# Residual sum on GpSimd, row scale on VectorE out of PSUM, output stores on the SyncE queue

### Which function is being tuned?

```python
def reference(x, pre_g, post_g, w_in, ln_g, ln_b, w_s, b_s, w_f, b_f, w_out):   # x: (32, 2048, 1024) float32
    h = rms_norm(x, pre_g)
    p = h @ w_in
    u_a, v_a, g_a, z_b, g_b = split(p)                   # 512 columns each
    a = spatial_gating(gelu(u_a), gelu(v_a), w_s, b_s, ln_g, ln_b) * silu(g_a)
    b = fourier_mix(z_b, w_f, b_f) * silu(g_b)           # real part of a 2-D DFT per group, then a linear map
    y = concat([a, b]) @ w_out
    return x + rms_norm(y, post_g)                       # the part that the diff touches
```

### Which lines change?

Per output chunk, VectorE now does one operation for each PSUM half, y times the row factor times post_g, into `ot`; GpSimd adds `ot` and the residual in place; SyncE issues the store, at the place of "wb" in the list. Residual loads from chunk 6 on are issued three chunks ahead instead of five.

```diff
@@ -113,8 +113,8 @@
             yield ("wf", 16 * b + p)
             if p >= 1:
                 yield ("wb", 16 * b + p - 1)
-                if p + 5 < 16:
-                    yield ("xr", 16 * b + p + 5)
+                if 3 <= p < 13:
+                    yield ("xr", 16 * b + p + 3)
 
             if p < 12 and p % 4 < 2:
                 q = p // 4 + 1
@@ -407,6 +407,10 @@
                     else:
                         d._wait_ge(mm["gate"], 16 * b + 12 + 4 * (s - 4))
                     d.then_inc(ld_xr[s], 16)
+                elif kind == "wb":
+                    b, p = divmod(o, 16)
+                    s, i = p % N_XR, out_chunk(p)
+                    h.dma_start(out=out_h[b, i * 128:(i + 1) * 128, :], in_=xr[s])._wait_ge(fin_done, o + 1).then_inc(st_out[s], 16)
 
         @block.tensor
         def _(h):
@@ -799,24 +803,18 @@
                     sg = quarter(sgb, g, q)
                     h.scalar_tensor_tensor(out=sg, in0=pM[bank[kind, o, 0]][:].rearrange("p (k c) -> p k c", k=2), scalar=bfc[:, g:g + 1], in1=sg,
                                            op0=ALU.add, op1=ALU.mult)._wait_ge(mm["B"], o + 1).then_inc(bo_done, 1)
-                elif kind == "wf":
-                    b, i = divmod(o, 16)
+                elif kind == "wb":
                     if o == 0:
                         h.wait_ge(ld_pg, 16)
-                    if i == 0:
-                        h.wait_ge(mm["AO"], 5 * b + 5)
+                    if o % 16 == 0:
+                        h.wait_ge(mm["AO"], 5 * (o // 16) + 5)
                     if o >= 2:
                         h.wait_ge(fin_done, o - 1)
+                    h.wait_ge(ry_done, o + 1)
                     for dh in range(2):
                         cs = slice(dh * 512, (dh + 1) * 512)
-                        h.tensor_tensor(out=ot[o % 2][:, cs], in0=pM[bank[kind, o, dh]][:], in1=postg[:, cs], op=ALU.mult
-                                        )._wait_ge(sqy_done, 2 * o + dh + 1).then_inc(yg_done, 1)
-                elif kind == "wb":
-                    s = o % 16 % N_XR
-                    h.wait_ge(yg_done, 2 * o + 2)
-                    h.wait_ge(ry_done, o + 1)
-                    h.scalar_tensor_tensor(out=xr[s], in0=ot[o % 2], scalar=col(RY, 1, o), in1=xr[s], op0=ALU.mult, op1=ALU.add
-                                           )._wait_ge(ld_xr[s], 16 * (xr_count(o) + 1)).then_inc(fin_done, 1)
+                        h.scalar_tensor_tensor(out=ot[o % 2][:, cs], in0=pM[bank["wf", o, dh]][:], scalar=col(RY, 1, o), in1=postg[:, cs], op0=ALU.mult, op1=ALU.mult
+                                               )._wait_ge(sqy_done, 2 * o + dh + 1).then_inc(yg_done, 1)
 
         @block.gpsimd
         def _(h):
@@ -855,9 +853,9 @@
                         h.wait_ge(fin_done, o - 7)
                     h.tensor_tensor(out=col(RY, 1, o), in0=col(TY, 1, o), in1=c_mh, op=ALU.pow)._wait_ge(ty_done, o + 1).then_inc(ry_done, 1)
                 elif kind == "wb":
-                    b, p = divmod(o, 16)
-                    s, i = p % N_XR, out_chunk(p)
-                    h.dma_start(out=out_h[b, i * 128:(i + 1) * 128, :], in_=xr[s])._wait_ge(fin_done, o + 1).then_inc(st_out[s], 16)
+                    s = o % 16 % N_XR
+                    h.wait_ge(ld_xr[s], 16 * (xr_count(o) + 1))
+                    h.tensor_tensor(out=xr[s], in0=ot[o % 2], in1=xr[s], op=ALU.add)._wait_ge(yg_done, 2 * o + 2).then_inc(fin_done, 1)
             for s in range(N_XR):
                 h.wait_ge(st_out[s], 16 * XR_PER_BATCH[s] * NB)
     return nc
```

### Where does the old version spend its time?

How to read it: one execution, slowest core, us unless ns; L and a number is a source line. 1 busy time by engine, 2 the same in 40 slices (tenths; PEclk the granted TensorE clock), 3 DMA queues, 4 the chain that set the end, 5 groups by cost and what they waited for, 6 DMA issues and landing times.

```text
span 930.7 us, 13140 instructions; the slowest of 8 cores (921.2 to 930.7 us)
## 1 busy us (share of the span) xinstructions
PE 826.2 (89%) x4304; PEld 415.7 (45%) x4304; DVE 572.4 (61%) x860; ACT 373.8 (40%) x761; POOL 263.2 (28%) x520
## 2 busy tenths in 40 slices
PE   0596999689997999979999899988999799989994
PEld 0253544354443554444444454554444345554441
DVE  0645566469873545658884555548885455548884
ACT  2141538332344455532333555442332564532331
POOL 0022223203442223312442324221343332311342
PEclk9997999799999899999999899999999899999997
DMA  8977766331796531512687324503489425004385
GB/s 253 309 213 230 202 204 160 135 108 52 246 264 236 181 112 71 182 30 107 207 280 281 137 82 145 164 18 137 125 283 316 140 88 181 1 1 136 119 286 184
DMA packets 45058, 153.71 MB, mean 165 GB/s; under 512 B 5536, under 2 KB 5696, under 8 KB 44864
## 3 DMA queue, kind: packets, MB, share of 16 engines
q1 hardware_dynamic: 35776, 119.31, 42.0%
q0 software_dynamic: 9216, 33.56, 9.1%
HBM read 119.26 MB, written 33.55 MB: 164 GB/s over the span
## 4 chain that ended last, share of the span: by engine, by line
PE 68%; issue 13%; DVE 7%; POOL 5%; ACT 2%; DMA 2%; SPq 1%; ACTq 0%; POOLq 0%; DVEq 0%
PE p_M L434 26%; PE p_M L555 24%; PE p_M L474 7%; PE p_M L432 6%; DVE s_H L707 2%; DMA s_he<-w_in 2%; POOL s_stt L842 2%; PE p_M L538 1%; PE p_M L517 1%; ACT s_xs L574 1%; POOL s_gu L847 1%; PE p_M L449 1%; PE p_M L524 1%; POOL s_stt L831 1%; DVE s_sgb L800 1%
## 5 line engine op out<-in xcount | busy, mean ns | idle before, releaser
L434 PE MATMUL p_M<-s_H,s_wi 128*128 128x512 bf16 x1536 | 353.3, 386 | 28.5 <-DVE s_H L707 23.6
L434 PEld LDWEIGHTS p_M<-s_H,s_wi 128*128 128x128 bf16 x1536 | 150.8, 99 | 219.2 <-DVE s_H L707 25.3
L847 POOL TENSOR_TENSOR s_gu<-s_gu,s_sga 128x512 bf16<-128x512 bf16 x64 | 73.5, 1151 | 250.1 <-ACT s_sga L619 250.1
L652 ACT ACTIVATE s_gv<-p_M 128x512 f32<-128x512 f32 x128 | 75.2, 593 | 165.4 <-PE p_M L555 165.4
L555 PE MATMUL p_M<-s_wo,s_gu 128*128 128x512 bf16 x512 | 121.0, 379 | 5.1 <-DVE s_sgb L800 5.1
L555 PE MATMUL p_M<-s_wo,s_sgb 128*128 128x512 bf16 x512 | 120.9, 379 | 0.0
L432 PE MATMUL p_M<-s_wi,s_H 128*128 128x512 bf16 x512 | 115.7, 385 | 5.9 <-DVE s_H L707 4.8
L707 DVE TENSOR_TENSOR s_H<-s_xt,p_M 128x1024 bf16<-128x1024 f32 x64 | 74.1, 1217 | 73.9 <-PE p_M L449 73.9
L812 DVE TENSOR_TENSOR s_zt<-p_M,s_postg 128x512 f32<-128x512 f32 x128 | 82.4, 685 | 37.7 <-ACT s_gv L652 36.0
L574 ACT ACTIVATE s_xs<-s_xs 128x1024 f32<-128x1024 f32 x62 | 65.3, 1054 | 58.6 <-DMA s_xs<-x 58.1
L750 DVE SCALAR_TENSOR_TENSOR p_M<-p_M,s_cols,s_cst 128x512 f32<-128x512 f32 x64 | 48.0, 751 | 57.9 <-PE p_M L491 57.8
(11 more groups left out here) (86 smaller groups left out, 860.2 us busy)
## 6 DMA issues: line engine op xcount, KB each, us to landing
s_xt<-xT SPq DMA_DIRECT2D x64, 512.0 KB, 6.6
s_xs<-x SPq DMA_DIRECT2D x62, 512.0 KB, 6.8
s_he<-x SPq DMA_DIRECT2D x24, 512.0 KB, 5.5
s_ho<-x SPq DMA_DIRECT2D x24, 512.0 KB, 6.9
out<-s_he POOLq DMA_DIRECT2D x24, 512.0 KB, 5.8
out<-s_ho POOLq DMA_DIRECT2D x24, 512.0 KB, 6.6
s_vn<-x SPq DMA_DIRECT2D x18, 512.0 KB, 6.7
out<-s_vn POOLq DMA_DIRECT2D x16, 512.0 KB, 6.3
```

Source lines behind the costliest of these rows:

```text
L434: m = h.matmul(pm[:].rearrange("p (a c) -> p a c", a=2), lhsT=wi[:, k, c0 + 128 * j:c0 + 128 * (j + 1)], rhs=halves(Hn[:, k, :]), start=k ...
L652: h.activation(out=gv[j % 2][:], in_=pM[bank[kind, o, dh]][:], func=AF.Square, scale=1.0 / 32.0, accum_out=col(SSY, 2, o, dh))._wait_ge(mm ...
L847: h.tensor_tensor(out=gus, in0=gus, in1=sga[o % 2][:], op=ALU.mult)._wait_ge(sga_done, o + 1).then_inc(gm_done, 1)
```

### How fast was the old version?

| | us |
|---|---|
| median of 3 runs | 934.69 (934.19 to 935.21) |
| profiled execution, its own time | 932.24 |
| span of its profile, slowest core | 930.7 (all cores 921.2 to 930.7) |
| TensorE busy | 826.2 (89%) |
| VectorE busy | 572.4 (61%) |
| ScalarE busy | 373.8 (40%) |
| GpSimd busy | 263.2 (28%) |
| DMA, mean rate over the span | 165 GB/s |
| the 16 matmuls of one output chunk, in the chain of waits | 3.45 |
| the three small GpSimd operations of one chunk's row factor, first start to last end | 1.08 (274.54 to 275.62) |

### Faster or slower?

The edit cost 1.4% of the run time.

The kernel after takes 948.21 us (median of 4 runs, 944.51 to 950.35), the one before 934.95 us (934.19 to 936.73): a ratio of 1.0135, 95% interval 1.0098 to 1.0172. It is slower by about 13 us (1.35%).

What follows compares the result with a forecast made beforehand. The prediction took TensorE to bound the output stage, with VectorE hidden behind it. It summed 934.7 + 13 (three seams between batches) + 1.7 (end of the program) to about 949 us, range 940 to 962 us.

Steps and rivals of the forecast that it cites:

- Nothing to win in the output stage: Output stage, once per batch: TensorE is busy nearly throughout and hides the relieved VectorE, so no gain, provided GpSimd keeps up.
- GpSimd keeps up: Output stage, per chunk: sum 2.3 us plus the root's small operations 1.1 us, 3.4 us against TensorE's 3.45 us or more.
- The loads of the next batch start behind the last sum: Seams between batches: xT and x loads wait in SyncE's queue until near 283.7 us; x near 295 instead of 290.6 us.
- The delay passes one to one: Three seams between batches: TensorE is already stalled there, so x's delay costs 4.3 us each, 13 us in all.
- The end loses 2.7 us by the later sum: End of program: 2.7 us added by the later sum, perhaps 1 us saved by the other store queue; 1.7 us net.
- The strongest way to no loss: Seams: transfer queues without early xT loads deliver x near 291 us, stall does not grow, 934 us; within 0.2%: chance 0.05.

### Why was the prediction right, and where its sizes were off?

The main cause of the loss: the change puts stores that wait for the residual sums into the SyncE queue, in front of the xT and x loads of the next batch, and that queue is in order. The kernel before, with nothing but a wait for a batch's last sum ahead of those loads, took 944.90 us against 933.31 us; the changed kernel, with those loads moved ahead of its last four stores, took 932.71 us against 948.21 us. Each against the kernel before as it was measured beside it, that is a ratio of 0.9984 instead of 1.0135. The loss comes with the hold on the loads and goes with it.

- *Nothing to win in the output stage, as TensorE bounds it and hides VectorE.* Right: VectorE was freed of 68 us, and the four stages went from 232.1 to 234.1 us. The prediction had zero; the 2.0 us, 0.5 us a stage, most likely come from PSUM. The VectorE operation that gives a chunk's two banks back has moved one step down the list, from "wf" to "wb", and stands behind the two bias products of the Fourier part there. At the third chunk, which gets the banks of the first, TensorE waits. First output stage of the kernel after, timeline:

```profile
222.89 1.40 DVE L804 SCALAR_TENSOR_TENSOR s_sgb<-p_M,s_cols,s_sgb 128x512 bf16<-128x512 f32 x2
...
224.20 1.40 DVE L816 SCALAR_TENSOR_TENSOR s_zt<-p_M,s_stt,s_postg 128x512 f32<-128x512 f32 x2
224.81 0.60 PE L542 MATMUL p_M<-s_T,s_WB 128*128 128x512 bf16 x2
...
225.75 1.89 PE L559 MATMUL p_M<-s_wo,s_gu 128*128 128x512 bf16 x8 [0.34 <-ACT s_gv L656]
```

  VectorE is done with the first chunk at 225.60 us (224.20 + 1.40) and the third begins at 225.75 us. The releaser in the brackets, ScalarE's square, is not the one: the square of the first chunk had long been done. This wait accounts for 0.34 of the 0.5 us. The reading is from the trace and the program's bank order; no run tested it.
- *GpSimd keeps up, at an estimated 2.3 us for the sum and 3.4 us a chunk.* Right: the sum took 2.35 us. In float32 it takes per element about what the bfloat16 product of 512 elements took (1024 elements in 2355 ns, 512 in 1151 ns). The Trainium skill, GPSIMD Engine Reference, section 3.1, has 4497 ns for a float32 add of 2048 elements; half of it is an estimated 2.25 us, and the trace is close to that. Had the stores stayed on GpSimd, the engine would not have kept up: that kernel took 966.13 us.
- *The loads of the next batch start behind the last sum, near 283.7 us, and x is there near 295 us instead of 290.6 us.* Right in mechanism: 283.5 us and 295.9 us at the first seam of the slowest core. The loads were taken too fast: from the end of the last sum to x 11.3 us were predicted and 12.8 us measured (283.08 to 295.88). 3.5 MB at 326 GB/s had been taken; the window showed 280 GB/s. Why it was less was not tested.
- *The delay passes one to one, 4.3 us a seam, 13 us in all.* This is the step that was off, and in three ways. Measured were 16.7 us between the stages, 5.6 us a seam, by the medians over the cores; the parts are known as means, which add up to 6.1 us a seam. First, the delay was larger: counted from the last w_out matmul, x was first squared 7.8 us later (12.5 to 20.2 us, mean of eight cores and three seams). Second, it did not pass one to one: TensorE's stall at v (its matmuls for v wait until ScalarE has got past the squares of x) grew by 6.6 us (1.0 to 7.6), but its second wait, for the row factors that are made from x, shrank by 1.8 us (4.1 to 2.3), so that 4.8 us were left. Third, the clock was left out: the same matmuls took 1.3 us a seam longer, with TensorE at the 1.2 GHz level for 6.1 us a seam more. That 4.8 us lies so near 4.3 us is luck.
- *The end loses 2.7 us by the later sum and gains perhaps 1 us by the other store queue, net 1.7 us lost.* This term was wrong in sign: 3.5 us were gained. The later sum was right (2.6 us: from the last matmul to the end of the last sum 4.4 us before, 7.1 us after), but stores issued by SyncE save 6.1 us there, as the kernel before with the stores moved alone shows (13.7 to 7.6 us from the last matmul to the end). Of these, 5.2 us are one instruction of GpSimd at the end of the program, named DRAIN: 5.29 us where GpSimd issued the stores, 0.05 us where it issued none; the prediction did not have it.
- *The strongest way to no loss: empty transfer queues deliver x as fast as 4 us behind its issue.* It did not happen: x was issued from 286.5 us and squared at 295.9 us. It stands behind 2 MB of xT in the same queue; that this is the reason was not tested.

So the time, 948.2 us against 949 us predicted, is nearer than the terms: 13 + 1.7 predicted, 16.7 + 2.0 - 3.5 = 15.2 measured, and part of the agreement is errors that cancel. Of the 2 us between 15.2 and the 13.3 by which the kernel got slower, 1.1 are in the part ahead of the first output stage, which varies by some us between cores and runs; the rest is that the parts come from one execution and medians over cores, the time from the slowest core of four executions.

### What carries over to other kernels?

A queue that issues in order carries its waits to everything behind it. Before a store that waits for late compute is moved to the queue that prefetches, look at what stands behind it in that queue, and move those loads in front: here the same change then cost nothing (0.9984 of before, interval 0.9961 to 1.0007). And relief of an engine that was not the limit bought nothing, while its new user, GpSimd, came within 0.1 us a chunk of setting the pace.

### What did the runs show of the hardware that was not expected?

- The engine that issues the stores changed the end of the program more than the stores. In each kernel whose stores GpSimd issued, its DRAIN at the end of the program took 5.29 us on every core; in each kernel whose stores SyncE issued, 0.05 us or less. What the instruction waits for no run shows. A 512 KB store itself landed at best 2.9 us from its issue by GpSimd and 2.6 us by SyncE. The medians lie further apart, but the other transfers in flight differ too: with the sum on GpSimd alone, stores that GpSimd issued landed in a median of 4.6 us. Kernel before, then after:

```profile
DMA to landing us min/median/max: 2.9/6.2/11.8
```

```profile
DMA to landing us min/median/max: 2.6/4.0/7.9
```

- The Trainium skill, Trainium Kernel Development and Optimization, section Key Constraints, says that issuing transfers from several engines only saves the sequencer's issue time. These runs show one thing more: a second engine also keeps one stream's waits from the other stream (one added wait ahead of the loads on SyncE cost 11.6 us).
- Part of the price of the longer stall was clock, but not at every seam. In the stretches behind the first seam of core 7 the granted clock was 0.97 before and 0.98 after, behind the second 0.97 and 0.93, behind the third 0.98 and 0.96. By the means over the cores, TensorE's stall at v was 1.0 us a seam before and 7.6 us after, and its time at the 1.2 GHz level in the three stretches rose from 24.7 to 43.1 us. With the wait alone added to the kernel before it was 38.8 us; with the loads moved ahead in the kernel after, 24.5 us. A single seam in the timeline would have missed it.
